# Two of the four means of the pooling branch computed in the next column group

### What is the reference?

```python
h = rmsnorm(x, norm_g)
z = h @ w_in
q_a, k_a, v_a, g_a, u_p, g_p, q_m, g_m = split(z, IN_OFFSETS)
y_a = moba_attention(q_a, k_a, v_a) * silu(g_a)
# multiscale_pool: for g, w in enumerate((2, 4, 8, 16)), channels of group g:
#   cnt = minimum(t + 1, w); mean = (cumsum[t] - cumsum[t - w]) / cnt
#   pooled[g] = mean - u_p ;  mixed[g] = pooled[g] @ w_pool[g]
y_p = mixed * pool_scale * silu(g_p)
y_m = memory_attention(q_m, mk, mv) * silu(g_m)     # mk, mv = split(rmsnorm(mem) @ w_mem_kv)
out = rmsnorm(x + concat(y_a, y_p, y_m) @ w_out) * final_norm_g
```

### What was edited?

`window_means` takes the indices of the windows that it does. Those of windows 2 and 4 are computed at the sixth piece (index 5) of GA1, one step later than before; those of windows 8 and 16 at the fourth piece (index 3) of GP. The sums, the operations and the place of the mixing matmuls stay as they were.

```diff
-            def window_means():
+            def window_means(own):
 
-                for i, w in enumerate(WINDOWS):
+                for i in own:
+                    w = WINDOWS[i]
                     total = (sum_a, sum_b)[i % 2]
                     first = slice(PAD, PAD + WINDOWS[-1])
                     rest = slice(PAD + WINDOWS[-1], PAD + S)
...
                 if g == GA1 and a == 3:
                     window_sums()
-                if g == GA1 and a == 4:
-                    window_means()
+                if g == GA1 and a == 5:
+                    window_means((0, 1))
+                if g == GP and a == 3:
+                    window_means((2, 3))
```

### What does the profiler show before the change?

One profiled execution on the slowest core, in us unless ns is written; L12 is line 12 of the kernel. 1 busy time (PEld: TensorE's weight loads), 2 busy tenths in 40 slices (PEclk: granted clock), 3 DMA queues, 4 the chain that ended last, 5 costly groups with the idle time before them and its releaser, 6 DMA issues.

```text
span 428.9 us, 5922 instructions
## 1 busy us (share of the span) xinstructions
PE 420.0 (98%) x2244; PEld 362.4 (84%) x2244; DVE 303.6 (71%) x330; ACT 241.2 (56%) x325; POOL 39.4 (9%) x64
## 2 busy tenths in 40 slices
PE   9999999999999999999999999999999999999993
PEld 8888888888888888888889888888899888888882
DVE  4876865366787699856565689797667488897852
ACT  6864784384263766464465443755565566765611
POOL 1000000000050000000000230502000211000160
PEclk9999999999999999999999999999999999999998
DMA  8999969999979738746336354564646999468023
GB/s 280 414 415 420 404 199 371 119 302 330 161 182 270 255 97 314 234 141 196 100 116 228 98 189 151 165 216 169 241 148 190 249 411 301 175 242 294 4 87 109
DMA packets 28252, 96.34 MB, mean 225 GB/s; under 512 B 3777, under 2 KB 4289, under 8 KB 27329
## 3 DMA queue, kind: packets, MB, share of 16 engines
q1 hardware_dynamic: 24624, 83.26, 57.8%
q10 hardware_dynamic: 2448, 8.52, 5.5%
q0 software_dynamic: 1152, 4.19, 5.3%
HBM read 93.87 MB, written 2.10 MB: 224 GB/s over the span
## 4 chain that ended last, share of the span: by engine, by line
PE 90%; DVE 5%; issue 3%; ACT 1%; POOL 0%; DVEq 0%; POOLq 0%; ACTq 0%
PE ps L623 32%; PE ps L626 16%; PE ps L639 4%; PE ps L641 4%; PE ps L640 4%; PE ps L680 3%; PE ps L682 3%; PE ps L681 3%; PE ps L663 3%; PE ps L665 3%; PE ps L664 3%; PE ps L604 3%; DVE w_lo L1099 2%; PE ps L611 1%; PE ps L762 1%
## 5 line engine op out<-in xcount | busy, mean ns | idle before, releaser
L1099 DVE TENSOR_TENSOR w_lo<-w_raw,w_hi 128x1024 fp32r<-128x1024 f32 x133 | 165.6, 1263 | 72.8 <-ACT w_hi L864 72.2
L623 PE MATMUL ps<-xT,w_hi 128*128 128x512 f32 x640 | 202.2, 397 | 0.4 <-DVE w_lo L1099 0.4
L864 ACT ACTIVATE w_hi<-w_raw 128x1024 fp32r<-128x1024 f32 x133 | 137.9, 1055 | 82.3 <-PE ps L626 52.8
L626 PEld LDWEIGHTS ps<-xT,w_lo 128*128 128x128 f32 x640 | 120.3, 188 | 28.3
L626 PE MATMUL ps<-xT,w_lo 128*128 128x256 f32 x640 | 125.9, 278 | 0.0
L623 PEld LDWEIGHTS ps<-xT,w_hi 128*128 128x128 f32 x640 | 97.8, 189 | 0.9 <-DVE w_lo L1099 0.6
L567 POOL TENSOR_TENSOR gate<-gate,att 128x1024 f32<-128x1024 f32 x4 | 9.6, 2406 | 149.5 <-ACT part_b L1041 149.5
L976 ACT ACTIVATE part_b<-ps 128x1024 f32<-128x1024 f32 x11 | 11.3, 1025 | 18.2 <-PE ps L626 18.2
L640 PE MATMUL ps<-w_lo,yT 128*128 128x512 f32 x46 | 17.9, 390 | 0.0
L639 PE MATMUL ps<-w_hi,yT 128*128 128x512 f32 x46 | 17.9, 390 | 0.0
L641 PE MATMUL ps<-w_hi,yT 128*128 128x512 f32 x46 | 17.9, 389 | 0.0
(11 more groups left out here) (207 smaller groups left out, 621.7 us busy)
## 6 DMA issues: line engine op xcount, KB each, us to landing
w_raw<-in_w_in SPq DMA_DIRECT2D x94, 512.0 KB, 4.6
w_raw<-in_w_out SPq DMA_DIRECT2D x30, 512.0 KB, 4.8
w_raw<-in_w_mem_kv SPq DMA_DIRECT2D x13, 512.0 KB, 12.2
x_t_raw<-in_x_t SPq DMA_DIRECT2D x8, 256.0 KB, 12.9
rows<-in_x ACTq DMA_DIRECT2D x2, 1024.0 KB, 10.1
rows<-in_mem ACTq DMA_DIRECT2D x2, 1024.0 KB, 11.0
x_f<-in_w_in SPq DMA_DIRECT2D x4, 512.0 KB, 7.0
x_f<-in_w_in POOLq DMA_DIRECT2D x4, 512.0 KB, 10.8
```

The source lines that it names most:

```text
L623: pe.matmul(ps[:, bank0(g) + f, :], hi[:, t, f * P:(f + 1) * P], moving[:, kt], start=(kt == 0), stop=(kt == KT - 1), skip_group_check=True)
L626: m = pe.matmul(ps[:, bank0(g) + f, 0:S], lo[:, t, f * P:(f + 1) * P], moving[:, kt, 0], start=False, stop=(kt == KT - 1), skip_group_chec ...
L864: act.activation(halves_of(n)[0], whole_of(n), ACT.Copy).then_inc(hi_done, 1)
L1099: dve.tensor_tensor(lo, whole_of(n), hi.bitcast(F32), ALU.subtract).then_inc(lo_done, 1)
```

### How fast was the old version?

| | before |
|---|---|
| time, median of 3 runs | 431.48 us (430.58 to 432.95) |
| profiled execution: time, span | 430.73 us, 428.9 us |
| PE busy | 420.0 us (98%) |
| DVE busy | 303.6 us (71%) |
| ACT busy | 241.2 us (56%) |
| POOL busy | 39.4 us (9%) |
| chain that ended last | PE 90%, DVE 5%, issue 3%, ACT 1% |
| granted TensorE clock, mean | 0.996 |

### What happened to the run time?

Slower: a run takes 1.4% more time than it did.

| | before | after |
|---|---|---|
| time, median of 6 runs each | 431.08 us (430.58 to 432.95) | 437.15 us (436.57 to 438.01) |
| ratio to before, 95% interval | | 1.0136 (1.012 to 1.0152) |
| profiled execution: time, span | 430.73, 428.9 us | 436.57, 434.6 us |
| PE busy | 420.0 us (98%) | 421.5 us (97%) |
| DVE busy | 303.6 us (71%) | 303.4 us (70%) |

The changed kernel is slower by 1.36%, 5.9 us by the ratio; the spans of the two profiled executions differ by 5.7 us. The profiled execution after is the fastest of its six; the spans of the other five were 434.9 to 436.1 us. VectorE's work did not change.

A forecast was written before the change was run, and what follows sets the result against it. TensorE, back to back from 1.0 to 421.4 us, was taken to bound the kernel. 431.48 plus 3.6 us of later mixing gave 435.1, with a possible clock cost on top; predicted 435.3 us, range 434.1 to 438.6.

The forecast's parts named there:

- The wait: At the mixing matmuls: the last mean ends near 281.1, so TensorE, ready at 277.04, waits about 4.1 us.
- The chain moved forward: Behind the pool gate's second split: the evacuation, tanh, the product on GpSimd and what hangs on it come 1.47 us earlier.
- The wait of 0.43 us for a low part goes: At the pool gate's second piece: its low part is ready near 260.4, so TensorE's 0.43 us wait at 263.41 goes.
- No slack behind the mixing, so all of the delay reaches the end: From the mixing on, TensorE has no slack: mixing 3.6 us later makes the end 3.6 us later, 435.1 us.
- The clock: Behind the 4.1 us wait: granted clock at half rate, 2 to 3.5 us more, 437 to 439; chance one in five.

### Why was the prediction right in its sign and low in its size?

The main cause first. The change computes the last two means (windows 8 and 16, the second pair) at index 3 of the pool gate's group, and so behind VectorE's split of that group's eighth piece, while TensorE reads them behind the sixth. TensorE, which has no slack, stood idle for 4.39 us. As a wait of 0.43 us that the kernel before had went away, the mixing matmuls began 3.94 us later (281.41 after 277.47). The idle time then cost a second time: the granted clock fell to 0.50 for 3.4 us, and the next matmuls took 1.75 us more. 3.94 + 1.75 = 5.69 us is the whole difference of the spans of the two profiled executions, 434.6 after 428.9. (The medians of six executions differ by 6.07 us; the part above 5.69 has no trace.)

How each part was shown, by the spans cut at the start of the mixing:

| kernel | mixing begins | from there to the end | mean clock |
|---|---|---|---|
| before | 277.47 | 428.9 - 277.47 = 151.43 | 0.996 |
| after | 281.41 | 434.6 - 281.41 = 153.19 | 0.993 |
| after, TensorE kept busy in the gap | 281.18 | 432.7 - 281.18 = 151.52 | 0.994 |
| second pair at index 0 of the pool gate's group | 277.02 | 428.5 - 277.02 = 151.48 | 0.997 |
| second pair at index 2, the first profiled execution | 278.68 | 430.2 - 278.68 = 151.52 | 0.994 |
| first pair put back, second moved | 281.52 | 434.7 - 281.52 = 153.18 | 0.990 |

Behind the mixing each of these kernels takes 151.4 to 151.5 us, however late it mixes, save the two in which TensorE was idle for 4.39 us: they take 1.7 us more. When 19 small matmuls that nobody reads filled the gap, the mixing was still 3.71 us late, but the time fell from 437.15 to 434.59 us, ratio 1.0082 instead of 1.0136. (The mean clock of a whole run says less, since it also holds the idle end of the kernel, where it is low too: 0.994 to 0.997 in the traces without a fall before the end.)

The prediction's steps:

1. *The wait.* It said that the last mean would end near 281.1 and that TensorE, ready at 277.04, would wait about 4.1 us. TensorE's last matmul ended at 276.62 + 0.40 = 277.02, the last mean at 281.27, and the wait was 4.39. The 0.3 us that were missed are 0.17 us on the last mean's end, of which 0.11 were there before any mean (a split that began at 250.64 before began at 250.75), and 0.14 us from its end to the first matmul.
2. *The chain moved forward.* It said that the evacuation of the attention gate's sums, its tanh and what hangs on them would come 1.47 us earlier, as two means leave their path. The evacuation began at 263.05 instead of 264.41, and the split behind the chain at 274.61 instead of 275.96: 1.36 and 1.35 us, or 1.46 with the run's later start by 0.11 taken out. Right; without this shift the wait would, by this sum, have been longer by as much. It is the second pair's leaving that shifts the chain, not the first pair's step: with the first pair put back at its old place the mixing waited 4.39 us as well and the kernel took 436.8 us.
3. *The wait of 0.43 us for a low part goes.* It went. With the second pair at the pool gate's first piece (index 0) nothing waits for a mean and no other wait came: the mixing began at 277.02 instead of 277.47, and the kernel took 430.28 us, ratio 0.998 (0.9966 to 0.9993).
4. *No slack behind the mixing, so all of the delay reaches the end.* Right: with the gap filled the mixing began 3.71 us late, and the kernel took 434.59 - 430.94 = 3.65 us more than the one before. The prediction's term was 3.6; the changed kernel's own delay was 3.94.
5. *The clock.* This step failed, in its chance and in its price. The prediction saw the second cost, but gave it one chance in five, and made 435.1 without it the likeliest case. Its ground was the end of the kernel before, where it read that the clock held until 425.4, 4.0 us past the last matmul, and it took this for an edge that a wait of 4.1 us would seldom cross. The stretch from 425 to 426 has a mean of 0.80, which puts the fall at 425.6, 4.2 us past the last matmul; and it was no edge: over the eight traces the clock at the idle end fell 1.9 to 5.2 us past the last matmul.

   In the changed kernel it fell 4.6 us after the last matmul ahead of the wait (281.64 after 277.02), 0.2 us behind the restart; with the first pair put back, 5.2 us after it (282.3 after 277.13), 0.8 us behind the restart. So a wait shorter than the delay that is seen can bring the fall on. All ten executions of these two kernels were at 436.57 us or above, and both of their traces show the fall.

   The price was put at 2 to 3.5 us; it was 1.75. With the measured terms the sum is 431.08 + 3.94 + 1.75 = 436.8. The range up to 438.6 held the time only because it allowed for the case that was called unlikely.

With the second pair at the third piece (index 2) the wait was 2.1 us, and twelve executions fell into seven at 432.0 to 433.4 us and five at 434.1 to 435.6; with that gap filled, eight stayed at 432.0 to 433.2. So even half the wait seems to cost the clock in some executions and not in others. This is inferred from times, as no trace caught it; the idle ends above show only that 1.9 us without a matmul can be enough.

The Trainium skill, page "TensorE: Matmul & The Clock Gate", part 1 and its section "Terms", has the gate pass either four or eight of every eight pulses, and puts the penalty at about the throttled time times one half. The trace agrees: in stretches of 0.1 us only 0.50 and 1.00 stand, save where one passes into the other, and 3.4 us at 0.50 went with 1.75 us of delay, where an estimate by that page's rule gives 1.7.

### What carries over to other kernels?

Before work is moved to a later step of an engine, look up when its reader is ready, not only whether the engine has room: here the first and the fourth piece (index 0 and 3) of the same group as the place of the second pair differ by 6.7 us of kernel time (ratios 0.998 and 1.0136) for the same 1.5 us of work. A wait of some us on a TensorE that is otherwise full should be priced twice, once for the delay and once for the half clock behind it (1.7 us here). The second needs a chance and not an edge: by their times all ten executions with the 4.4 us wait had it, and perhaps five of twelve with 2.1 us. How long the clock holds in one trace's idle end is one draw out of a wide spread (1.9 to 5.2 us here). If such a wait can't be avoided, matmuls that nobody reads may fill it; here they gave back 437.15 - 434.59 = 2.6 us by the medians, 2.3 by the ratios and 434.6 - 432.7 = 1.9 by the profiled spans, of which 0.2 is an earlier mixing.

### What did the runs show of the hardware?

- The granted clock fell behind the wait, not in it: 1.00 through 4.39 idle us, then 0.50 for 3.4 us of full work, from about 281.64 (0.2 us after TensorE had started again) in the changed kernel, and from 282.3 (0.8 us after) with the first pair put back.
- At the idle end of the kernel the clock fell 1.9, 1.9, 2.0, 2.1, 3.3, 4.2, 4.7 and 5.2 us after the last matmul in the eight traces (both kernels and the six experiments).
- A wait of 2.1 us left the time at 432.0 to 433.4 us in seven executions and gave 434.1 to 435.6 in five of the same kernel. Filled with matmuls, eight executions lay between 432.0 and 433.2.
- The record of the granted clock does not fit the durations at the start: it says 1.00 from the first us of the kernel before, but there 22 rows of matmuls on the tile of ones took 4.98 us, 0.23 us each, where 38 rows of the same matmuls took 4.41 us in the filled gap, 0.12 each. By the durations TensorE began at half rate. The row of these matmuls, and the stretch from 1 to 2 us:

```profile
1.00 4.98 PE L762 MATMUL ps<-ones 128*128 128x128 f32 x22 [1.00 <-POOL ones L517]
1.00:2.00 1.00, 1.00 (x4) 1.00 (x5) 0.00 (x0) 0.33 (x1) 0.80 (x6) 1.00 0.20 24
```

- Small matmuls of 128 columns on a tile of ones were enough to keep the clock at 1.00: 4.41 us of them in place of the idle time, 1.00 in every stretch from there to the last matmul.
